# Moving the low part of one weight unit in four from GpSimd to VectorE, in the group loop of a hybrid SSD/Conformer/PEER block

## The chip, the cores and the metric

One core of a Trainium2 chip runs the whole program in one launch. The metric is the device time of that core in microseconds (us); before the change it is 2667.59 us, the median of three runs. The engines are TensorE (PE; its weight loads are listed apart as PEld), VectorE (DVE), ScalarE (ACT), GpSimd (POOL) and SyncE (SP, which issues DMAs here). Each has its own instruction queue and works through it in order; they meet only at semaphores.

## The reference, cut to what matters

```python
def mixer(u, w_in, ...):
    proj = u @ w_in                       # 272 rows (16 meta + 256) x 2048, times 2048 x 14368
    z, xbc, dt_raw, cf_in, gate_raw = jnp.split(proj, [...], axis=-1)
    xbc = jax.nn.silu(causal_dwconv(xbc, ssd_conv_w, ssd_conv_b))      # 4 taps
    ...
    y = ssd_chunked(...)                  # per head, 8 groups of 4 heads
    y = gated_rmsnorm(y, z, ssd_norm_w);  y_ssd = y @ ssd_out
    c = causal_dwconv(c_val * jax.nn.sigmoid(c_gate), cf_dw_w, cf_dw_b)  # 31 taps
    c = jax.nn.silu(layer_norm(c, cf_ln_g, cf_ln_b));  y_cf = c @ cf_out
    return (g_ssd * y_ssd + g_cf * y_cf) @ w_o

# h = LN(alpha*h + mixer(h));  h = LN(alpha*h + peer(h))
```

All arrays are float32. After the mixer, `peer` picks 16 of 16384 experts per token and head, gathers their rows from HBM and sums them.

## The kernel before

**Slabs and units.** Every weight matrix of the mixer is taken in slabs of 256 columns (`SW`), and each slab in four units (`UNITS`) of 4 x 128 rows. In this text the units are q0 to q3; q3 is "the fourth unit". A product in float32 precision is made of three matrix products on rounded numbers (fp32r): high weight times high activation, high times low, low times high (L464 to L466). So each unit goes through four engines: SP loads it into `raw[q]` (L307), ScalarE rounds it into `whi[q]` (the high part, L738), GpSimd subtracts, `wlo[q] = raw[q] - whi[q]` (the low part, L391, 128 x 1024 elements), and TensorE runs its 24 matmuls (`unit`). There is one buffer of each kind per unit number. So `whi[q]` is written again once TensorE has finished that unit in the slab before (`unit_done`), and `raw[q]` is loaded again once the low part has been made (`lo_ready`). `lo_ready` and `hi_ready` each count all units in order.

**Groups.** After one slab for dt come 8 groups of five slabs each: S1 the x columns (L791, short convolution), S2 the B and C columns, S3 the Conformer values, S4 z, S5 the Conformer gate. Group 0 is written out, 1 to 7 are a hardware loop on each engine. TensorE's order in a group is S1, S2, two small products (L517, L519), S3, transposes (L528 to L532), units q0 and q1 of S4, scores (L542), state (L547), units q2 and q3 of S4, the y products (L560, L561), S5, and a sum of squares. Then come 32 slabs of the branch outputs, 8 of `w_o`, 8 of the query weights, and the expert stage, where GpSimd issues the gathers.

**VectorE's order in group g.** `norm_glu` of the group before (L1100 to L1112, after ScalarE's L829), `rmask` (L1162, for L517), the taps 0 to 4 of the 31-tap convolution of the group before (first L1125, then L1130), `short_conv(g, 0)` (six L1145, reads PSUM), taps 5 to 12, `short_conv(g, 1)` (six L1145), `seg` (L1174), taps 13 to 18, L1188 to L1190 (read the transposes), taps 19 to 23, L1195, L1200, L1205, L1210 to L1215 (which releases the y products through `s_ready`), a wait for the y products, L1220, L1224, and taps 24 to 30. Each tap is two instructions. TensorE starts S3 only after `short_conv(g, 0)` (`conv_ready`), and VectorE starts `short_conv(g, 1)` only after ScalarE has made L791 of S2.

The order on each engine is written out by hand; no scheduler moves anything.

Of the kernel before, what the change touches and what calls it, by code (L numbers as in the profile page):

```python
# [31 lines left out]
SW = 256  # L32
# [16 lines left out]
UNITS = 4  # L49
# [9 lines left out]
UB = 4  # L59

# [3 lines left out]
def build(nc, A, out):  # L64
# [5 lines left out]
    with ExitStack() as ctx:  # L70
# [119 lines left out]
        hi_ready, lo_ready, unit_done = sem("hi_ready"), sem("lo_ready"), sem("unit_done")  # L190
# [87 lines left out]

        def settle(eng):


            eng.sem_inc(waited, 1)
# [3 lines left out]
        def _(sp):  # L286
# [14 lines left out]
            def load(s, w, at):  # L301

                for q in range(UNITS):
                    if not (isinstance(s, int) and s == 0):
                        sp.wait_ge(lo_ready, s * UNITS + (q + 1 - UNITS))
                        settle(sp)
                    sp.dma_start(raw[q][:, :, :], unit_rows(w, q, at, SW)).then_inc(raw_loaded[q], 16)  # L307

            def load_bc(s, g):

                for q in range(UNITS):
                    sp.wait_ge(lo_ready, s * UNITS + (q + 1 - UNITS))
# [23 lines left out]
            with sp.Fori(0, GROUPS) as g:  # L336
                load(g * 5 + S_GROUP, w_in, g * SW + OFF_XBC)
                load_bc(g * 5 + (S_GROUP + 1), g)
                load(g * 5 + (S_GROUP + 2), w_in, g * SW + OFF_VAL)
                load(g * 5 + (S_GROUP + 3), w_in, g * SW)  # L340
                load(g * 5 + (S_GROUP + 4), w_in, g * SW + OFF_CGATE)
            with sp.Fori(0, NS) as i:
# [16 lines left out]
            sp.wait_ge(lo_ready, S_END * UNITS)  # L359
# [10 lines left out]
        def _(pool):  # L370
# [17 lines left out]
            def low_parts(s, mine=range(UNITS)):  # L388
                for q in mine:
                    pool.wait_ge(hi_ready, s * UNITS + (q + 1))  # L390
                    pool.tensor_tensor(wlo[q][:, :, :], raw[q][:, :, :], f32(whi[q][:, :, :]), ALU.subtract).then_inc(  # L391
                        lo_ready, 1)

            with pool.Fori(0, S_WQ + 2) as s:
# [43 lines left out]
        def _(pe):  # L438
# [15 lines left out]
            def unit(s, q, bank0, act, tiles=2):  # L454

                pe.wait_ge(lo_ready, s * UNITS + (q + 1))
# [12 lines left out]
            def product(s, bank0, act, tiles=2):  # L469
                for q in range(UNITS):  # L470
                    unit(s, q, bank0, act, tiles)
# [17 lines left out]
            product(0, 0, h_all, tiles=1)  # L489
# [4 lines left out]
            product(S_GROUP, 0, h_all)  # L494
# [12 lines left out]
            def group(g, first=False):  # L507
                if not first:
                    pe.wait_ge(proj_copied, g * 5 + 3)
                    product(g * 5 + S_GROUP, 0, h_all)  # L510
                pe.wait_ge(proj_copied, g * 5 + 5)
                product(g * 5 + (S_GROUP + 1), 2, h_all)
# [9 lines left out]
                product(g * 5 + (S_GROUP + 2), 0, h_all)  # L522
# [12 lines left out]
                for q in range(2):  # L535
                    unit(g * 5 + (S_GROUP + 3), q, 2, h_seq)
# [13 lines left out]
                for q in range(2, UNITS):  # L550
                    unit(g * 5 + (S_GROUP + 3), q, 2, h_seq)
# [13 lines left out]
                product(g * 5 + (S_GROUP + 4), 2, h_all)  # L565
# [156 lines left out]
        def _(act):  # L722
# [7 lines left out]
            def high_parts(s, units=range(UNITS), bc=None):  # L730

                for q in units:
# [5 lines left out]
                    act.activation(whi[q][:, :, :], raw[q][:, :, :], ACT.Copy).then_inc(hi_ready, 1)  # L738

# [33 lines left out]
            high_parts(S_GROUP)  # L773
# [768 lines left out]
```

## Time and profile before

| what | value |
|---|---|
| median of 3 runs | 2667.59 us (2665.38 to 2673.48) |
| profiled execution | 2666.51 us, its span 2664.6 us, 1.9 us lie around it |
| mean granted TensorE clock | 0.942 |
| busy share of the span: PE, DVE, ACT, POOL | 80%, 58%, 27%, 58% |
| the eight groups | about 83 to 747 us of the span |
| period of a looped group | 85.35 us |

The profile is one execution. A timeline row has its start and length in us, the engine, the source line, the operation, what it writes and reads, how many like it follow each other, and in brackets how long the engine had been idle before it and what released it. Rows of the waits have the engine and line that waited, whom for, the total, the count and the longest. Rows of the windows give busy us and counts of each engine in a stretch, then the granted clock (PEclk, 1.00 is 2.4 GHz, 0.50 is 1.2 GHz), the DMA share and GB/s. A row's length runs from its start to its end and so has in it the time that an instruction is held up after its start. Looped groups repeat to a few hundredths of a us, so one is read: the one from 404.90 us.

### The profile page before, as it was taken

The page shows a single profiled execution, that of the slowest core. Times are in us where ns is not written, and L with a number is a line of the kernel's source. Part 1 is how long each engine was busy: PE and PEld are TensorE (multiplying, and loading weights), DVE is VectorE, ACT ScalarE, POOL GpSimd, SP SyncE. Part 2 cuts the span into 40 slices and gives each one's busy share as a digit, 9 for nine tenths or more (in the row PEclk, how much of TensorE's full clock was granted, in tenths as well). Part 3 has the DMA queues.
Part 4 walks back from the last instruction along what each step waited for, and adds up shares of the span by engine and source line. Part 5 has one row for each costly group of instructions (what it writes and reads, how often), then busy time and mean ns, then how long its engine had stood idle before and what let it go on. Part 6 is the DMA issues. An engine that isn't in the chain of part 4 may idle for free.

```text
span 2664.6 us, 33220 instructions
## 1 busy us (share of the span) xinstructions
PE 2139.4 (80%) x11222; PEld 1539.3 (58%) x11222; DVE 1532.6 (58%) x2197; ACT 709.9 (27%) x968; POOL 1538.7 (58%) x882
## 2 busy tenths in 40 slices
PE   3897888888869999998657888787777777777776
PEld 3887878888769999998533444342223222222222
DVE  6577789777981222213785665666444544444444
ACT  2443434434333665543202101110110100000000
POOL 3566667676665988876565566564444434343332
PEclk9998989998889999999879999899999999999998
DMA  4444434443443565664689999999999999999997
GB/s 150 142 127 126 119 106 138 126 133 104 125 127 111 181 189 182 183 219 150 252 352 398 393 400 406 378 414 382 419 422 421 422 421 422 421 422 421 422 422 307
DMA packets 283994, 736.50 MB, mean 276 GB/s; under 512 B 16948, under 2 KB 216324, under 8 KB 217348
## 3 DMA queue, kind: packets, MB, share of 16 engines
q0 software_dynamic: 73728, 536.90, 48.8%
q1 hardware_dynamic: 210196, 198.72, 24.5%
q8 instruction: 38, 0.62, 0.1%
q14 instruction: 32, 0.26, 0.0%
HBM read 733.46 MB, written 2.10 MB: 276 GB/s over the span
## 4 chain that ended last, share of the span: by engine, by line
DMA 30%; issue 29%; POOL 22%; PE 10%; DVE 8%; POOLq 1%; ACT 0%; DVEq 0%; SPq 0%; ACTq 0%
POOL wlo L391 21%; DMA mem_b<-in_peer_v,route 18%; DMA gain<-in_peer_u,route 9%; PE ps L707 6%; PE ps L464 1%; PE ps L466 1%; PE ps L465 1%; DVE gain L1503 1%; POOL mem_b L398 1%; DMA mem_a<-in_peer_u,route 1%; DVE mem_a L1412 1%; DMA mem_a<-in_peer_v,route 1%; DMA spare<-in_peer_u,route 1%; PE ps L694 0%; DVE mem_a L1421 0%
## 5 line engine op out<-in xcount | busy, mean ns | idle before, releaser
L707 PE MATMUL ps<-mem_b,rinv 128*128 128x512 f32 x1920 | 912.0, 621 | 324.1 <-DMA mem_b<-in_peer_v,route 234.3
L391 POOL TENSOR_TENSOR wlo<-raw_all,whi 128x1024 fp32r<-128x1024 f32 x356 | 935.6, 2639 | 402.8 <-ACT whi L738 401.4
L707 PEld LDWEIGHTS ps<-mem_b,rinv 128*128 128x128 f32 x1920 | 358.9, 196 | 858.9 <-issue 467.0
L464 PE MATMUL ps<-h_split,whi 128*128 128x272 f32 (+1 forms) x2064 | 618.3, 300 | 42.7 <-DVE mem_a L1145 31.6
L466 PE MATMUL ps<-h_split,wlo 128*128 128x272 f32 (+1 forms) x2064 | 603.0, 292 | 0.0
L465 PE MATMUL ps<-h_split,whi 128*128 128x272 f32 (+1 forms) x2064 | 602.4, 292 | 0.0
L398 POOL DMA_INDIRECT mem_b<-in_peer_v,route x248 | 276.6, 1115 | 493.2 <-PE ps L707 422.5
L738 ACT ACTIVATE whi<-raw_all 128x1024 fp32r<-128x1024 f32 x356 | 373.3, 1057 | 618.9 <-PE ps L466 604.9
L464 PEld LDWEIGHTS ps<-h_split,whi 128*128 128x128 f32 x2064 | 405.3, 196 | 58.6 <-POOL wlo L391 37.8
L1503 DVE CUSTOM_DVE_ANT_0 gain<-gain,rows 128x2048 f32<-128x2048 f32 x120 | 279.9, 2333 | 274.8 <-DMA gain<-in_peer_u,route 266.3
L465 PEld LDWEIGHTS ps<-h_split,whi 128*128 128x128 f32 x2064 | 404.6, 196 | 5.2 <-issue 4.8
L466 PEld LDWEIGHTS ps<-h_split,wlo 128*128 128x128 f32 x2064 | 404.7, 196 | 0.0
L945 ACT ACTIVATE rinv<-ident,route 128x128 f32<-128x128 f32 x240 | 90.3, 398 | 800.8 <-PE ps L707 706.8
L1130 DVE SCALAR_TENSOR_TENSOR gain<-mem_a,cfw,gain 128x256 f32 (+11 forms) x480 | 251.8, 594 | 0.0
L1503 DVE CUSTOM_DVE_ANT_0 spare<-spare,rows 128x2048 f32<-128x2048 f32 x60 | 140.0, 2333 | 145.3 <-DMA spare<-in_peer_u,route 145.3
L1503 DVE CUSTOM_DVE_ANT_0 mem_a<-mem_a,rows 128x2048 f32<-128x2048 f32 x60 | 137.5, 2291 | 126.6 <-DMA mem_a<-in_peer_u,route 126.6
L398 POOL DMA_INDIRECT gain<-in_peer_u,route x124 | 153.1, 1235 | 62.4 <-issue 35.0
L464 PE MATMUL ps<-ym_split,whi 128*128 128x256 f32 x512 | 146.8, 287 | 20.9 <-DVE rows L1245 20.9
L465 PE MATMUL ps<-ym_split,whi 128*128 128x256 f32 x512 | 146.0, 285 | 0.0
L466 PE MATMUL ps<-ym_split,wlo 128*128 128x256 f32 x512 | 145.9, 285 | 0.0
L398 POOL DMA_INDIRECT mem_a<-in_peer_u,route x62 | 72.1, 1163 | 97.6 <-DVE route L1503 67.8
L464 PEld LDWEIGHTS ps<-ym_split,whi 128*128 128x128 f32 x512 | 99.4, 194 | 21.1 <-DVE rows L1245 21.1
(250 smaller groups left out, 2001.6 us busy)
## 6 DMA issues: line engine op xcount, KB each, us to landing
raw_all<-in_w_in SPq DMA_DIRECT2D x196, 512.0 KB, 3.6
raw_all<-in_w_in SPq DMA_DIRECT2D x64, 256.0 KB, 3.0
raw_all<-in_ssd_out SPq DMA_DIRECT2D x32, 512.0 KB, 3.4
raw_all<-in_cf_out SPq DMA_DIRECT2D x32, 512.0 KB, 3.3
raw_all<-in_w_o SPq DMA_DIRECT2D x32, 512.0 KB, 3.4
raw_all<-in_peer_wq SPq DMA_DIRECT2D x32, 512.0 KB, 14.6
mem_b<-in_peer_v,route POOLq DMA_INDIRECT x248, 15.3
rows<-in_x SPq DMA_DIRECT2D x2, 1024.0 KB, 8.8
```

The source lines that it names most:

```text
L391: pool.tensor_tensor(wlo[q][:, :, :], raw[q][:, :, :], f32(whi[q][:, :, :]), ALU.subtract).then_inc(lo_ready, 1)
L398: pool.indirect_dma_start(dst, None, table, bass.IndirectOffsetOnAxis(ap=index, axis=0)).then_inc(landed, 16)
L464: pe.matmul(o, w_hi, hi, start=(k == 0), stop=False)
L465: pe.matmul(o, w_hi, lo, start=False, stop=False)
L466: last = pe.matmul(o, w_lo, hi, start=False, stop=(k == KT - 1))
L707: last = pe.matmul(v_bank(tile_v, c), diag[b], vbuf[b][:, c * 512:(c + 1) * 512], start=False, stop=False, skip_group_check=True)
L738: act.activation(whi[q][:, :, :], raw[q][:, :, :], ACT.Copy).then_inc(hi_ready, 1)
L945: act.activation(diag[k % 4], ident[:, :], ACT.Copy, scale=wgt[:, 1 - par, k:k + 1]).then_inc(diag_ready, 1)
L1130: ins = dve.scalar_tensor_tensor(o, gsig[:, u, t0 - back:L - back], w, o, ALU.mult, ALU.add)
L1412: done(dve.tensor_tensor(hot[:, tt, :, :], partf[:, s, tt, :].unsqueeze(3).to_broadcast([P, n, TOPK, TOPK]), iota16[:, :].unsqueeze(1).uns ...
L1503: dve.tensor_tensor_reduce(ubuf[b], ubuf[b], rows[:, tile_u, :], 1.0, 0.0, ALU.mult, ALU.add, dots[:, par, k:k + 1]).then_inc(u_used, 1)
```

## The change

In the 40 slabs of the groups, VectorE makes the low part of q3, and GpSimd those of q0 to q2. The dt slab and all slabs after the groups stay with GpSimd alone. `lo_ready` becomes four semaphores, one per unit, so that TensorE and SP wait for the unit that they need. VectorE makes the low part of S1 ahead of `norm_glu`, of S2 behind `short_conv(g, 0)`, of S3 behind `seg`, of S4 behind L1190, and of S5 behind L1215, ahead of the wait for the y products. `BY_DMA` is empty, so the code for a third way (a negated copy on ScalarE and an accumulating DMA) issues nothing. ScalarE's last group and SP's first group are written out of their loops with the same instructions.

```diff
+BY_DMA = ()
+BY_DVE = (3,)
...
-        hi_ready, lo_ready, unit_done = sem("hi_ready"), sem("lo_ready"), sem("unit_done")
+        hi_ready, neg_ready, unit_done = sem("hi_ready"), sem("neg_ready"), sem("unit_done")
+        lo_ready = [sem(f"lo_ready{i}") for i in range(UNITS)]
...
+        def low_done(eng, s, q, stage):
+            if q in BY_DMA and stage == "group":
+                eng.wait_ge(lo_landed[q], s * 16 + (16 - 16 * S_GROUP))
+            else:
+                eng.wait_ge(lo_ready[q], s + (1 - 5 * GROUPS * (q in BY_DMA and stage == "late")))
...
-                        sp.wait_ge(lo_ready, s * UNITS + (q + 1 - UNITS))
+                        low_done(sp, s - 1, q, before)
...
-            with pool.Fori(0, S_WQ + 2) as s:
+            low_parts(0)
+            with pool.Fori(S_GROUP, S_SSD) as s:
+                for q in range(UNITS):
+                    if q in BY_DMA:
+                        add_raw(s, q)
+                    elif q not in BY_DVE:
+                        low_parts(s, (q,))
+            with pool.Fori(S_SSD, S_WQ + 2) as s:
                 low_parts(s)
...
-                pe.wait_ge(lo_ready, s * UNITS + (q + 1))
+                low_done(pe, s, q, stage)
...
+            def low_part(s, q):
+                dve.wait_ge(hi_ready, s * UNITS + (q + 1))
+                dve.tensor_tensor(wlo[q][:, :, :], raw[q][:, :, :], f32(whi[q][:, :, :]), ALU.subtract).then_inc(
+                    lo_ready[q], 1)
...
+                s = g * 5 + S_GROUP
+                low_parts(s)
                 if not first:
                     norm_glu(g - 1)
...
                 short_conv(g, 0)
+                low_parts(s + 1)
                 last_taps(5, 13)
...
                 last.then_inc(seg_ready, 1)
+                low_parts(s + 2)
                 last_taps(13, 19)
...
                                   ALU.mult).then_inc(xtm_ready, 1)
+                low_parts(s + 3)
                 last_taps(19, 24)
...
                     s_ready, 1)
 
+                low_parts(s + 4)
                 dve.wait_ge(y_done, g + 1)
```

VectorE at the end of `short_conv(g, 0)` in the looped groups, before the change (ISA rows are what waits or computes an address ahead of an instruction; the last row is tap 5):

```order
L1095 REGISTER_ALU
L1145 ISA [waits vec_step]
L1145 SCALAR_TENSOR_TENSOR mem_a<-ps,convw,mem_a 128x269
L1130 ISA [waits vec_step]
L1130 SCALAR_TENSOR_TENSOR gain<-mem_a,cfw,gain 128x256
```

The same place now (L1186 is the old L1145, L1171 the old L1130, L1148 is new):

```order
L1127 REGISTER_ALU
L1186 ISA [waits vec_step]
L1186 SCALAR_TENSOR_TENSOR mem_a<-ps,convw,mem_a 128x269
L1147 ISA
L1148 TENSOR_TENSOR wlo<-raw_all,whi 128x1024 [waits hi_ready]
L1171 ISA [waits vec_step]
L1171 SCALAR_TENSOR_TENSOR gain<-mem_a,cfw,gain 128x256
```

The low part of S2's q3 stands behind all six instructions of `short_conv(g, 0)` and ahead of tap 5; TensorE's fourth unit of S2 now waits for it.

GpSimd's loop over the slabs before the change:

```order
L394 ISA
L391 TENSOR_TENSOR wlo<-raw_all,whi 128x1024 [waits hi_ready]
L390 REGISTER_ALU
L391 TENSOR_TENSOR wlo<-raw_all,whi 128x1024 [waits hi_ready]
L390 REGISTER_ALU
L391 TENSOR_TENSOR wlo<-raw_all,whi 128x1024 [waits hi_ready]
L390 REGISTER_ALU
L391 TENSOR_TENSOR wlo<-raw_all,whi 128x1024 [waits hi_ready]
L394 REGISTER_ALU
L394 COMPARE_AND_BRANCH
```

Its loop over the 40 slabs of the groups now (L408 is the old L391):

```order
L417 ISA
L408 TENSOR_TENSOR wlo<-raw_all,whi 128x1024 [waits hi_ready]
L407 REGISTER_ALU
L408 TENSOR_TENSOR wlo<-raw_all,whi 128x1024 [waits hi_ready]
L407 REGISTER_ALU
L408 TENSOR_TENSOR wlo<-raw_all,whi 128x1024 [waits hi_ready]
L417 REGISTER_ALU
L417 COMPARE_AND_BRANCH
```

One of the four subtractions per slab is gone from GpSimd, 40 in all, and 40 stand on VectorE.

## Rows read from the trace of the kernel before

**Rows 1.** Windows, looped groups: busy us (count) by engine, PEclk, DMA, GB/s

```profile
300.00:500.00 200.00, 173.44 (x1307) 168.08 (x1305) 158.15 (x233) 84.03 (x99) 134.87 (x48) 0.91 0.42 121
```

**Rows 2.** Waits of PE between 75 and 830 us: total us, times, longest

```profile
PE ps L560 <- DVE mem_a L1215: 55.9, 8, 9.0
PE ps L464 <- DVE mem_a L1145: 31.6, 7, 4.5
```

**Rows 3.** Timeline of DVE through one looped group: start, length, engine, line

```profile
404.90 1.75 DVE L1100 RECIPROCAL rinv<-rinv 128x256 f32<-128x256 f32 x1 [10.00 <-ACT rinv L829]
...
414.54 2.92 DVE L1112 TENSOR_TENSOR mem_a<-mem_a 128x544 f32<-128x544 f32 x1
417.38 3.48 DVE L1162 TENSOR_TENSOR rows<-ident,cs 32x512 f32<-32x512 f32 x2
420.79 4.95 DVE L1125 TENSOR_SCALAR gain<-mem_a,cfw,pcol 128x256 f32 x2
425.67 3.24 DVE L1130 SCALAR_TENSOR_TENSOR gain<-mem_a,cfw,gain 128x256 f32 x8
428.84 2.51 DVE L1145 SCALAR_TENSOR_TENSOR mem_a<-ps,convw,mem_a 128x271 f32<-128x271 f32 x6
...
442.13 9.73 DVE L1130 SCALAR_TENSOR_TENSOR gain<-mem_a,cfw,gain 128x256 f32 x12
...
462.62 5.57 DVE L1205 TENSOR_TENSOR rows<-rows,mem_a 128x512 f32<-128x512 f32 x2
...
473.17 0.87 DVE L1220 SCALAR_TENSOR_TENSOR v<-mem_a,dcol,ps 128x256 f32<-128x256 f32 x2 [3.65 <-PE ps L561]
...
490.25 1.75 DVE L1100 RECIPROCAL rinv<-rinv 128x256 f32<-128x256 f32 x1 [10.00 <-ACT rinv L829]
```

**Rows 4.** Timeline of POOL in the same group

```profile
414.21 2.66 POOL L391 TENSOR_TENSOR wlo<-raw_all,whi 128x1024 fp32r<-128x1024 f32 x1 [0.71 <-ACT whi L738]
417.16 2.55 POOL L391 TENSOR_TENSOR wlo<-raw_all,whi 128x1024 fp32r<-128x1024 f32 x1 [0.29 <-ACT whi L738]
420.19 5.41 POOL L391 TENSOR_TENSOR wlo<-raw_all,whi 128x1024 fp32r<-128x1024 f32 x2 [0.47 <-ACT whi L738]
426.29 4.83 POOL L391 TENSOR_TENSOR wlo<-raw_all,whi 128x1024 fp32r<-128x1024 f32 x1 [0.69 <-ACT whi L738]
...
454.67 12.97 POOL L391 TENSOR_TENSOR wlo<-raw_all,whi 128x1024 fp32r<-128x1024 f32 x4 [3.48 <-ACT whi L738]
```

**Rows 5.** Timeline of DVE where POOL does nothing: same instructions undisturbed

```profile
750.03 0.72 DVE L1112 TENSOR_TENSOR mem_a<-mem_a 128x544 f32<-128x544 f32 x1
750.78 0.73 DVE L1125 TENSOR_SCALAR gain<-mem_a,cfw,pcol 128x256 f32<-128x256 f32 x2
```

**Rows 6.** Timeline of POOL and DVE around a long instruction with two inputs

```profile
873.53 2.40 POOL L391 TENSOR_TENSOR wlo<-raw_all,whi 128x1024 fp32r<-128x1024 f32 x1 [0.48 <-ACT whi L738]
...
874.18 6.03 DVE L1257 TENSOR_TENSOR gain<-gain,rinv 128x4096 f32<-128x4096 f32 x1
```

**Rows 7.** Timeline of POOL beside taps on DVE, after the groups

```profile
752.81 12.73 POOL L391 TENSOR_TENSOR wlo<-raw_all,whi 128x1024 fp32r<-128x1024 f32 x5 [7.32 <-ACT whi L738]
```

**Rows 8.** Timeline of ACT: rounding released by the unit PE just finished

```profile
422.07 1.06 ACT L738 ACTIVATE whi<-raw_all 128x1024 fp32r<-128x1024 f32 x1 [1.96 <-PE ps L466]
425.16 1.06 ACT L738 ACTIVATE whi<-raw_all 128x1024 fp32r<-128x1024 f32 x1 [2.02 <-PE ps L466]
```

**Rows 9.** Windows: PE after its wait for L1145, columns as rows 1

```profile
434.00:435.00 1.00, 1.00 (x6) 1.00 (x6) 1.00 (x4) 0.00 (x0) 0.00 (x0) 0.50 0.34 119
435.00:436.00 1.00, 1.00 (x10) 1.00 (x9) 1.00 (x3) 0.00 (x0) 0.00 (x0) 0.99 0.00 0
```

**Rows 10.** DMA view, 404 to 490 us: issues, KB each, median us to landing

```profile
raw_all<-in_w_in SPq DMA_DIRECT2D x16, 512.0 KB, 3.6
```

**Rows 11.** Waits of PE between 60 and 130 us (group 0)

```profile
PE ps L501 <- DVE mem_a L1087: 6.3, 1, 6.3
...
PE ps L560 <- DVE mem_a L1215: 2.0, 1, 2.0
```

More of the change, by code:

```diff
@@ L335, in _, with load_group @@
                                  d2[u:u + 1, :].to_broadcast([HD, KT])).then_inc(param_loaded, 16)
[L336 to L337 removed]
+            def load_group(g, before="group"):
+                load(g * 5 + S_GROUP, w_in, g * SW + OFF_XBC, before)
                 load_bc(g * 5 + (S_GROUP + 1), g)
[L339 to L342, printed above, removed]
+                load(g * 5 + (S_GROUP + 2), w_in, g * SW + OFF_VAL, "group")
+                load(g * 5 + (S_GROUP + 3), w_in, g * SW, "group")
+                load(g * 5 + (S_GROUP + 4), w_in, g * SW + OFF_CGATE, "group")
+            load_group(0, "first")
+            with sp.Fori(1, GROUPS) as g:
+                load_group(g)
+            load(S_SSD, w_in, OFF_GSSD, "group")
+            load(S_SSD + 1, ssd_out, 0)
+            with sp.Fori(1, NS) as i:
                 load(i * 2 + S_SSD, w_in, i * SW + OFF_GSSD)
@@ L535, in group @@
                 for q in range(2):
-                    unit(g * 5 + (S_GROUP + 3), q, 2, h_seq)
+                    unit(g * 5 + (S_GROUP + 3), q, 2, h_seq, stage="group")
                 pe.wait_ge(seg_ready, g + 1)
@@ L550, in group @@
                 for q in range(2, UNITS):
-                    unit(g * 5 + (S_GROUP + 3), q, 2, h_seq)
+                    unit(g * 5 + (S_GROUP + 3), q, 2, h_seq, stage="group")
                 pe.wait_ge(mt_ready, g + 1)
@@ L728, in _, with high_parts @@
             act.nop().then_inc(sc_copied, 2)
-            def high_parts(s, units=range(UNITS), bc=None):
+            def high_parts(s, units=range(UNITS), bc=None, negated=False):
                 for q in units:
@@ L784, in _, with group @@
             act.activation(edec[:, :], T1[:, 6 * HEADS:7 * HEADS], ACT.Copy).then_inc(tabs_copied, 1)
-            def group(g, first=False):
+            def group(g, first=False, last=False):
                 s = g * 5 + S_GROUP
-                high_parts(s + 1, (3,) if first else range(UNITS), bc=g)
+                high_parts(s + 1, (3,) if first else range(UNITS), bc=g, negated=True)
                 def newest_tap(i, tile):
@@ L831, in _ @@
             group(0, True)
-            with act.Fori(1, GROUPS) as g:
+            with act.Fori(1, GROUPS - 1) as g:
                 group(g)
+            group(GROUPS - 1, last=True)
             def sig_pair(i, base, s0, middle=lambda: None):
```

55 lines of the change are left out of this document (33 added, 22 removed).

## The prediction, made before the changed kernel was run

> **What bounds the kernel now.** The change acts in the groups alone, so I read those. The windows come first: in the looped groups no engine is busy all the time, TensorE for 173 of 200 us at a granted clock of 0.91, VectorE for 158, GpSimd for 135 [rows 1]. Then TensorE's waits, to see for whom it is idle: 55.9 us for L1215 and 31.6 us for L1145, both on VectorE, and next to nothing for GpSimd's low parts [rows 2]. Then VectorE's timeline: from L1100 at 404.90 to 469.52 it never stops (L1220 starts at 473.17 after 3.65 idle us), which is 64.6 of the group's 85.35 us (404.90 to 490.25) [rows 3]. The other 20.7 us are the y products, S5, the sum of squares and ScalarE's L829, at whose end VectorE has sat idle for 10.0 us [rows 3]. So the loop is closed by VectorE's 64.6 us, and GpSimd can only matter through it.
>
> It does. L1112 takes 2.92 us in the group and 0.72 where GpSimd rests, the two L1125 take 4.95 against 0.73 [rows 3, 5]. Each of these stands beside a low part of 2.4 to 2.9 us on GpSimd [rows 4]: the two engines take turns at something that both need. L1145, which reads PSUM, is not held up: six take 2.51 us while the part issued at 426.29 runs [rows 3, 4]. That part shows the other side. It takes 4.83 us instead of 2.4, since it waits until the eight L1130 have ended at 428.91 and then goes beside L1145 [rows 3, 4]. So a part either takes its turn between two VectorE instructions, which costs VectorE about 2.15 us (L1112: 2.92 - 0.72 = 2.2), or waits the run out and costs nothing. Both happen: the first of the four from 454.67 waits out a run of taps too (12.97 us for four that need 9.6), while five parts in 12.73 us beside taps of the same kind took turns all the time [rows 4, 7]. In the 64.6 us stand 16 parts, and by the same comparison 14 of them hold VectorE up.
>
> **The change, part by part.** The price of a low part on VectorE: L1257 is a two-input instruction of 4096 elements. It ends at 880.21, GpSimd's part ahead of it at 875.93, so 4.28 us for 4096 and an estimate of 1.1 us for 1024 [rows 6]. Bounds: below 0.7 (L1112 with 544 elements), above 3.3 if it must first sit out a whole part of GpSimd. I take 1.1 and add turns where the walk below meets one.
>
> S1's and S5's part cost nothing. S1's stands ahead of L1100, in the 10.0 idle us; S5's stands behind L1215, where VectorE waits 3.65 us for the y products anyway [rows 3]. If that cover were gone each would cost 1.1 us. Three are left on the path: S2, S3, S4, together 3.3 us per group. Removed from beside the path are GpSimd's fourth parts: that of S2 (issued 414.21) held up L1112, that of S3 (426.29) nobody, those of S4 and S5 one instruction each, so three turns or 6.4 us. That balance of +3.1 us would be all, if nobody else moved. I walk the group to see what moves.
>
> Stretch A, to the end of S2's low part. VectorE is through with L1112 at 415.2 instead of 417.4, then two L1162 (0.6 each, an estimate from L1112's 0.72 for a few more elements, each starting 0.08 before the last one's end) and two L1125 (0.65): 417.1. The three parts of S3 come at 417.16, 420.19 and about 423.2, released by S2's units on TensorE, which nothing has moved [rows 4]. Eight taps take 3.2 us, L1145 2.4, the low part 1.1: 423.8 undisturbed. Three turns make it 430.25, two or three parts waiting or running beside L1145 make it 428.1. Before, L1145 ended at 431.35 [rows 3]. **Gain 1.1 or 3.2 us.** I take 3.2, as a part in exactly this run of taps waited before [rows 3, 4].
>
> TensorE loses there. It wants q3 of S2 at 422.07, when its third unit is through, and used to be done at 425.16 [rows 8], after which it ran L517 and L519 and waited 4.5 us (31.6 / 7 [rows 2]) until L1145 ended at 431.35: 1.8 us for the two. Now q3 comes at about 428. The unit, 3.1 us at full clock, and L517 and L519 lie behind that wait instead of ahead of it, 4.9 us. After the old wait the clock stayed at 0.50 until 435, 3.5 us [rows 9], which costs the same 1.7 us as before. So S3 starts 6.6 us (3.1 + 1.8 + 1.7) behind VectorE's low part; before it started with the end of L1145. TensorE had about 5 us in hand at the transposes (an estimate: 431.35 + 12.3 for S3 + 1.7 for the clock + 1.3 for the transposes is 446.7, and L1188 reads them at 451.86), and this uses them up. I count 0.5 us of wait for `short_conv(g, 1)`: ScalarE has its columns copied 6.8 us behind the low part (4.8 for the unit, 1.06 to round, 0.9 to copy), and VectorE is there after 16 taps of 0.4 us.
>
> Stretch B, from there to L1188. Before: 20.5 us (431.35 to 451.86), of which 4.9 are turns in the twelve taps (9.73 us against 12 x 0.4) [rows 3], so 15.6 without. Now 15.6 + 1.1 + 0.5, and S3 being 6.6 us late on TensorE puts S4's parts on GpSimd just beside S3's low part and the taps: a turn of 1.7 on the low part, 2.2 on the first tap, and 2.15 more if the third takes its turn. 21.1 or 23.3 us. **Loss 0.6 or 2.8 us.** I take 2.8, since parts arriving in these twelve taps took turns before.
>
> Stretch C, L1188 to L1215. Three parts of S5 instead of four beside L1200 and L1205 (four instructions, the last two 5.57 us against 1.3 [rows 3]), so -2.1, and +1.1 for S4's low part, with 0.3 kept for scores that come late. **Gain 0.7 us.**
>
> Sum: 3.2 - 2.8 + 0.7 = 1.1 us per group, between -1.0 (1.1 - 2.8 + 0.7) and +3.3 (3.2 - 0.6 + 0.7). Times seven: 7.7 us, between -7 and +23.
>
> SP is moved too: its in-order queue stands at q3 of S2 until 428, with the loads of S3's fourth and S4's first three units behind it. They land about 3.6 us after issue and then every 2.2 us [rows 10]: 431.7 for S3's fourth, which ScalarE can round only from 433 on. No cost.
>
> Group 0 has no taps, so TensorE bounds it. It waited 6.3 us for L1087 ahead of L501 [rows 11]. Now q3 of S1 also waits for that, plus 1.1 for the low part, and takes 4.9 us, mostly in half clock, none of it hidden: +6, less 2 for one turn fewer in the chain that ends with L1087, less 1.7 for S2's first unit, which is now at full clock. The 2.0 us wait for L1215 at its end [rows 11] shrinks by 0 to 2. I take 2 us lost, 0 to 5.
>
> After the groups nothing changes. 7.7 - 2 = 5.7 us gained: 2666.5 (the span of 2664.6 plus 1.9) becomes 2660.8. Against the median, 1.1 us above the profiled execution, it is 2661.9. I say **2661 us**.
>
> Which rule decides a turn, the traces leave open. The Trainium skill, in "SBUF — State Buffer", section "Who interferes with whom", has an exclusive lock that whoever issues first holds for the whole instruction, with the other engine fully blocked. By that rule a waiting part would get the port at the end of the current instruction and never wait out eight; the trace agrees at L1112 and disagrees at 426.29, and taken strictly it gives the second rival's time, about 2676.
>
> **The rivals.** (1) *GpSimd's parts wait runs out more often.* With a quarter fewer parts, VectorE is more often in an unbroken run when one comes, as at 426.29 and 454.67. Then A gives 3.2, B loses 0.6 only, and C loses one more turn (2.1): 3.3 to 5.4 us per group, 23 to 38 less 2: 2630 to 2646, middle 2642. Against it: rows 7, where no part waits.
> (2) *Strict turns, and TensorE late* (the other side). Each part takes a turn at the next instruction. A gives 1.1, B loses 2.8, C gains 0.7: -1.0 per group, -7 in all, and -2 to -3 in group 0: 2676. If the clock stays low for one more stretch of 3.5 us after the longer wait, TensorE's transposes come after VectorE wants them, 0.5 to 1 us more per group: 2680. It decides from the point at which TensorE's lateness behind S2's q3 (6.6 us) exceeds what it had in hand (5) plus what A and B have made VectorE later.
> (3) *It does nothing there.* The turns merely move: each removed part is replaced by a longer exposure of another, and the three low parts eat the rest. 0 per group, -2: 2668.
>
> **How the numbers follow.** This kernel's measurement cannot tell less than 0.3%, 8 us, from no change: faster is below 2659.6, slower above 2675.6. The forecast (2652 to 2668) 0.40, of which 0.12 lie below 2659.6; rival 1 0.28; rival 2 0.19, of which 0.02 stay below 2675.6; rival 3 0.13. Faster: 0.12 + 0.28 = 0.40. Slower: 0.17. Same: 0.28 + 0.13 + 0.02 = 0.43. The range leaves out the lower half of rival 1 and the end of rival 2: 2640 to 2678.
>
> **What the profile will show.** A low part on VectorE near 1.2 us, or 3.2 with a turn. L1112's successor at 0.7 us. VectorE's stretch from L1100's to L1215's successor at 63.5 us instead of 64.6, and the period at 84.3. TensorE waiting for VectorE's low part at the fourth unit of S2, 6 us seven times, and no longer for the short convolution. Three instead of four long instructions among L1200 and L1205. Group 0 longer by 2 us. I am wrong if TensorE stays busy through S2, if VectorE's stretch is shorter than 61.5 us (rival 1), or if the transposes or `short_conv(g, 1)` show waits of over 1 us for TensorE (rival 2).

## The result, and the profile of the changed kernel

The changed kernel takes 2635.36 us (median of 4 runs, 2629.18 to 2646.15), the kernel before on the same chip 2669.12 us (4 runs): a ratio of 0.988, 95% interval 0.984 to 0.992. That is 34 us or 1.2% faster, and below the range of the prediction (2640 to 2678). The profiled execution took 2638.63 us, its span 2636.7 us.

The windows of the changed kernel, same columns and stretch as [rows 1]. GpSimd makes 38 parts instead of 48 in 200 us and is busy for as long (134.89 us against 134.87), since its time has its waits in it:

```profile
300.00:500.00 200.00, 178.78 (x1361) 172.12 (x1360) 164.75 (x273) 87.75 (x103) 134.89 (x38) 0.95 0.45 128
```

TensorE's waits between 75 and 830 us, as [rows 2]. The wait for the short convolution (31.6 us) is gone, the forecast wait for VectorE's low part has come, but with 28.2 us and not with 6 us seven times:

```profile
PE ps L589 <- DVE mem_a L1261: 55.4, 8, 8.0
PE ps L493 <- DVE wlo L1148: 28.2, 8, 8.8
```

VectorE's timeline through the group that starts at 395.80 us, as [rows 3]. Every instruction from L1144 to the first L1186 now has its undisturbed length. The low part is L1148:

```profile
395.80 1.75 DVE L1132 RECIPROCAL rinv<-rinv 128x256 f32<-128x256 f32 x1 [1.97 <-ACT rinv L860]
...
405.43 0.72 DVE L1144 TENSOR_TENSOR mem_a<-mem_a 128x544 f32<-128x544 f32 x1
406.06 1.27 DVE L1205 TENSOR_TENSOR rows<-ident,cs 32x512 f32<-32x512 f32 x2
407.26 0.72 DVE L1166 TENSOR_SCALAR gain<-mem_a,cfw,pcol 128x256 f32 x2
407.91 3.24 DVE L1171 SCALAR_TENSOR_TENSOR gain<-mem_a,cfw,gain 128x256 f32 x8
411.08 2.51 DVE L1186 SCALAR_TENSOR_TENSOR mem_a<-ps,convw,mem_a 128x271 f32<-128x271 f32 x6
413.52 1.20 DVE L1148 TENSOR_TENSOR wlo<-raw_all,whi 128x1024 fp32r<-128x1024 f32 x1
...
426.13 3.23 DVE L1148 TENSOR_TENSOR wlo<-raw_all,whi 128x1024 fp32r<-128x1024 f32 x1
429.28 9.11 DVE L1171 SCALAR_TENSOR_TENSOR gain<-mem_a,cfw,gain 128x256 f32 x12
438.31 0.74 DVE L1233 TENSOR_TENSOR rows<-ps,tm 128x256 f32<-128x256 f32 x2
...
445.12 5.20 DVE L1246 TENSOR_TENSOR rows<-rows,mem_a 128x512 f32<-128x512 f32 x2
450.24 3.43 DVE L1251 TENSOR_TENSOR rows<-rows,mem_a 128x512 f32<-128x512 f32 x2
...
454.58 0.42 DVE L1261 TENSOR_TENSOR mem_a<-mem_a,ps 128x256 f32<-128x256 f32 x1
```

The stretch from L1132 to L1261 is 59.2 us (395.80 to 455.00); it was 64.6. The same group on GpSimd, as [rows 4]. Three parts from 408.05 on, which need 2.4 us each:

```profile
402.00 2.39 POOL L408 TENSOR_TENSOR wlo<-raw_all,whi 128x1024 fp32r<-128x1024 f32 x1 [0.28 <-ACT whi L767]
408.05 5.36 POOL L408 TENSOR_TENSOR wlo<-raw_all,whi 128x1024 fp32r<-128x1024 f32 x1 [3.66 <-ACT whi L767]
413.36 9.95 POOL L408 TENSOR_TENSOR wlo<-raw_all,whi 128x1024 fp32r<-128x1024 f32 x1
423.27 2.40 POOL L408 TENSOR_TENSOR wlo<-raw_all,whi 128x1024 fp32r<-128x1024 f32 x1
425.88 2.40 POOL L408 TENSOR_TENSOR wlo<-raw_all,whi 128x1024 fp32r<-128x1024 f32 x1 [0.20 <-ACT whi L767]
```

The first, issued at 408.05, waits 3.0 us (5.36 less 2.40), until the taps end; the second, issued at 413.36, waits 7.5 us, through the low part and the 16 instructions of taps 5 to 12; the third, issued at 423.27, goes beside instructions that read PSUM. None of the three holds VectorE up.

It is not so in every group. Of the seven looped groups six last 79.6 to 80.9 us, and one, from 227.80, lasts 88.3 (before: 85.35). Up to the taps the two are alike to a hundredth of a us, and the part comes 0.14 us behind the start of the first L1171 in both. But here it takes its turn, and so do the next two. First VectorE, then GpSimd:

```profile
238.66 0.67 DVE L1205 TENSOR_TENSOR rows<-ident,cs 32x512 f32<-32x512 f32 x1
239.26 0.72 DVE L1166 TENSOR_SCALAR gain<-mem_a,cfw,pcol 128x256 f32 x2
239.91 9.60 DVE L1171 SCALAR_TENSOR_TENSOR gain<-mem_a,cfw,gain 128x256 f32 x8
249.44 2.52 DVE L1186 SCALAR_TENSOR_TENSOR mem_a<-ps,convw,mem_a 128x271 f32<-128x271 f32 x6
```

```profile
240.05 2.59 POOL L408 TENSOR_TENSOR wlo<-raw_all,whi 128x1024 fp32r<-128x1024 f32 x1 [3.66 <-ACT whi L767]
243.08 2.48 POOL L408 TENSOR_TENSOR wlo<-raw_all,whi 128x1024 fp32r<-128x1024 f32 x1 [0.44 <-ACT whi L767]
246.10 2.34 POOL L408 TENSOR_TENSOR wlo<-raw_all,whi 128x1024 fp32r<-128x1024 f32 x1 [0.54 <-ACT whi L767]
```

I call such a group *turned* and the other kind *held*; the words go by the part that meets taps 0 to 4, in stretch A below. One more or fewer turned group is about 8 us. That could make the wide spread of this kernel's runs (17 us), but only one of them has a trace, so it is not shown.

### The profile page after: what moved, and what is told of

Read it like the earlier page. It is cut to its first block, busy times and chain, and to the rows that moved or that the text cites. A ratio compares the mean times of both kernels' runs of the same rounds, so it can differ in the third digit from the quotient of the medians.

```text
span 2636.7 us, 32725 instructions
## 1 busy us (share of the span) xinstructions
PE 2127.1 (81%) x11222; PEld 1526.5 (58%) x11222; DVE 1529.2 (58%) x2237; ACT 709.8 (27%) x968; POOL 1493.6 (57%) x842
## 4 chain that ended last, share of the span: by engine, by line
DMA 30%; issue 29%; POOL 20%; PE 11%; DVE 8%; POOLq 1%; ACT 0%; DVEq 0%; SPq 0%; ACTq 0%
DMA mem_b<-in_peer_v,route 21%; POOL wlo L408 18%; DMA gain<-in_peer_u,route 6%; PE ps L736 6%; DMA mem_a<-in_peer_u,route 2%; PE ps L493 1%; PE ps L495 1%; PE ps L494 1%; POOL mem_b L427 1%; DVE mem_a L1459 1%; DMA mem_a<-in_peer_v,route 1%; PE ps L723 1%; POOL gain L427 1%; DVE gain L1550 1%; DVE mem_a L1550 0%
## 5 line engine op out<-in xcount | busy, mean ns | idle before, releaser
L408 POOL TENSOR_TENSOR wlo<-raw_all,whi 128x1024 fp32r<-128x1024 f32 x316 | 887.6, 2821 | 421.2 <-ACT whi L767 420.5
L493 PE MATMUL ps<-h_split,whi 128*128 128x272 f32 (+1 forms) x2064 | 613.6, 297 | 39.8 <-DVE wlo L1148 28.2
L1550 DVE CUSTOM_DVE_ANT_0 gain<-gain,rows 128x2048 f32<-128x2048 f32 x120 | 285.6, 2381 | 265.2 <-DMA gain<-in_peer_u,route 265.2
L493 PEld LDWEIGHTS ps<-h_split,whi 128*128 128x128 f32 x2064 | 399.2, 193 | 58.0 <-DVE wlo L1148 29.9
L494 PEld LDWEIGHTS ps<-h_split,whi 128*128 128x128 f32 x2064 | 398.7, 193 | 5.2 <-issue 4.8
L495 PEld LDWEIGHTS ps<-h_split,wlo 128*128 128x128 f32 x2064 | 399.0, 193 | 0.0
L1171 DVE SCALAR_TENSOR_TENSOR gain<-mem_a,cfw,gain 128x256 f32 (+11 forms) x480 | 259.6, 611 | 0.0
L493 PE MATMUL ps<-ym_split,whi 128*128 128x256 f32 x512 | 146.8, 287 | 20.9 <-DVE rows L1292 20.9
```

What stands on the lines that cost most here:

```text
L493: pe.matmul(o, w_hi, hi, start=(k == 0), stop=False)
L494: pe.matmul(o, w_hi, lo, start=False, stop=False)
L495: last = pe.matmul(o, w_lo, hi, start=False, stop=(k == KT - 1))
L1171: ins = dve.scalar_tensor_tensor(o, gsig[:, u, t0 - back:L - back], w, o, ALU.mult, ALU.add)
L1550: dve.tensor_tensor_reduce(ubuf[b], ubuf[b], rows[:, tile_u, :], 1.0, 0.0, ALU.mult, ALU.add, dots[:, par, k:k + 1]).then_inc(u_used, 1)
```

## The experiments

All stretches below are read from VectorE's timeline of each kernel. A runs from the start of the reciprocal at the head of the group (the old L1100) to the end of S2's low part, or of `short_conv(g, 0)` where the low part stands ahead of that; B from there to the first instruction that reads the transposes. Ratios are to the kernel before on the same chip, with 95% intervals.

| kernel | us | ratio | A | B | period, mean of 7 |
|---|---|---|---|---|---|
| before | 2665 to 2671 | 1 | 26.45 | 20.5 | 85.5 |
| changed, held / turned | 2635.4 | 0.988 | 18.9 / 25.3 | 23.4 / 24.6 | 81.4 |
| all_gpsimd | 2666.3 | 1.000 | 26.45 | 20.5 | 85.4 |
| s2_only | 2658.6 | 0.996 | 18.9 / 25.3 | 26.3 | 85.2 |
| all_but_s2 | 2662.0 | 0.998 | 26.5 | 20.1 | 85.0 |
| s2_s3_s4 | 2650.3 | 0.994 | 18.9 / 25.3 | 23.4 | 83.6 |
| rmask_early | 2677.3 | 1.004 | 24.5 | 24.2 | 87.0 |
| half_shift | 2624.0 | 0.984 | 18.35 | 23.15 | 79.5 |
| s2_early | 2662.3 | 0.997 | 18.9 | 23.0 to 29.5 | 84.6 |
| half_s2_early | 2623.1 | 0.982 | 18.35 | 23.1 | 79.4 |
| low_before_taps | 2643.1 | 0.991 | 24.2 | 19.7 | 82.3 |
| split2, split3 | 2639.6, 2640.1 | 0.990 | 24.3 | 19.5 | 82.2 |
| low_before_glu | 2643.7 | 0.990 | 24.6 | 19.6 | 82.3 |
| low_then_quarter | 2626.1 | 0.984 | 17.9 / 24.4 | 23.1 / 19.3 | 79.4 |
| low_then_rmask | 2624.7 | 0.984 | 20.4 | 20.9 | 79.7 |
| taps_reversed | 2682.5 | 1.005 | 25.2 | 24.3 | 88.0 |

### Which of the moved parts brings the gain

**all_gpsimd**: `BY_DVE = ()`.

> The changed code with BY_DVE empty: GpSimd makes all four low parts again, but the four semaphores, the split loops of SP, GpSimd and ScalarE stay. Every theory in which the gain comes from who makes the low part expects the time of the kernel before, 2669 us within 4. If the separate semaphores or the split loops were worth something by themselves, it would lie nearer to 2635.

2666.29 us, ratio 1.000 (0.999 to 1.001). Semaphores and loops are worth nothing.

The next three give single parts back to GpSimd, whose loop is written out by slab:

```diff
-BY_DVE = (3,)
+BY_DVE = ((), (3,), (), (), ())          # s2_only
+BY_DVE = ((3,), (), (3,), (3,), (3,))    # all_but_s2
+BY_DVE = ((), (3,), (3,), (3,), ())      # s2_s3_s4
...
-                    elif q not in BY_DVE:
-                        low_parts(s, (q,))
+                        if q not in BY_DVE[j]:
+                            low_parts(g * 5 + (S_GROUP + j), (q,))
```

> VectorE makes q3 of S2 alone, GpSimd all others. Theory (one held run): the gain of stretch A, 7.5 us in each group in which both of GpSimd's parts wait, comes from the one part of S2 that no longer holds up the product before the taps, so that the next part of GpSimd comes with the run of taps already going. Stretch A keeps its 18.9 us, VectorE loses no 3.23 us to S3's low part and gets back about 1 us of turns in stretch C: 2630 to 2645 us, stretch A 18 to 20 us. Rival (fewer parts): each part removed is worth one turn of about 2.15 us less 1.2 us; one of five gives a fifth to a third of the 33 us: 2658 to 2664 us, with stretch A near 25 us.

2658.61 us, ratio 0.996 (0.995 to 0.998). Stretch A is held (18.9 us) in five looped groups, turned in one and 21.0 us in the first, where the part waits too but the low part meets a turn (3.27 us): S2's part alone does bring the gain of A. But in the five groups B (26.3 us on average; 23.4 to 23.6 in the other two) takes most of it back, since S4's four parts and S3's fourth now meet taps 13 to 18. VectorE's timeline shows 15.54 us for the twelve instructions of them, five turns, where the changed kernel has 9.11 and a low part of 3.23:

```profile
435.00 15.54 DVE L1170 SCALAR_TENSOR_TENSOR gain<-mem_a,cfw,gain 128x256 f32 x12
```

> VectorE makes q3 of S1, S3, S4 and S5, GpSimd that of S2. One held run: GpSimd's fourth part of S2 takes its turn at the product ahead of the taps again (2.9 us instead of 0.72), the run of taps starts 2.2 us later with a part already there, and stretch A is back at 25 to 26.5 us; what is left is 1 us from S4 and S5 less 1.2 us or more for S3's low part: 2664 to 2676 us. Fewer parts: four fifths of the gain, 2640 to 2648 us.

2662.01 us, ratio 0.998 (0.997 to 0.999), 2 us under the range of the first theory. As that theory had it, A stays at 26.5 us. VectorE's timeline at the head of a group shows the same turns as [rows 3]:

```profile
409.81 2.92 DVE L1143 TENSOR_TENSOR mem_a<-mem_a 128x544 f32<-128x544 f32 x1
412.66 3.48 DVE L1204 TENSOR_TENSOR rows<-ident,cs 32x512 f32<-32x512 f32 x2
416.07 4.94 DVE L1165 TENSOR_SCALAR gain<-mem_a,cfw,pcol 128x256 f32 x2
```

Alone the two halves gain 9.9 and 6.5 us, together 34. Neither theory gets that: S2's part takes the turns out of A, and only with S3's and S4's fourth part off GpSimd too does B not fill up with them.

> The changed kernel with q3 of S1 and S5 given back to GpSimd. Theory (the low parts on VectorE ahead of norm_glu and behind L1215 lie in idle time and cost nothing, and of what they take from GpSimd only S5's part held VectorE up): stretches A and B as in the changed kernel, stretch C 0 to 2.1 us longer, 2630 to 2650 us. Rival (GpSimd's parts of S1 and S2 come earlier where it has one part less, and this sets how they meet the taps): stretch A changes sides, above 2655 us.

2650.30 us, ratio 0.994 (0.992 to 0.996). A and B are those of the changed kernel (one group turned here too), but for the first looped group, where A is 21.0 us. Stretch C, from the first read of the transposes to the end of L1261, is 18.85 us against 16.7, one turn more. The rest of the group is as long as it was (21.2 us on average against 21.3), so S1's and S5's low parts on VectorE cost nothing that can be seen. The two together on GpSimd cost 15 us, just over the top of what the theory allowed.

### What decides between held and turned

**rmask_early**: both `rmask` instructions go ahead of `norm_glu`. **half_shift**: only one does. **s2_early** and **half_s2_early**: the low part of S2 goes to right behind tap 4, in the changed kernel and in half_shift.

```diff
+                rmask_part(0)            # rmask_early: rmask_part(1) too
                 if not first:
                     norm_glu(g - 1)
-                for c in range(2):
...
+                rmask_part(1).then_inc(r_ready, 1)
                 last_taps(0, 5)
+                low_parts(s + 1)         # s2_early, half_s2_early
                 short_conv(g, 0)
-                low_parts(s + 1)
```

> The changed kernel with rmask (two instructions, 1.33 us) moved ahead of norm_glu, into the time in which VectorE waits for ScalarE. The run of taps starts 1.33 us sooner, while GpSimd's first part of S3 comes at the same time, so it comes 1.5 us into the run and not 0.14 us. If a part that comes once the run is well going always waits it out: all seven groups near 78.5 to 79.5 us, 2635 less 7 x 1.33 less up to one 8.7 us group, 2618 to 2627 us, and the runs closer together than 2629 to 2646. If what decided it was the place 0.14 us behind the start of a tap, and a later arrival takes its turn: stretch A 25 us in most groups, 2660 to 2680 us.

2677.33 us, ratio 1.004 (1.002 to 1.006): two instructions moved into idle time make it slower than before. All seven groups are turned. The taps start only 0.83 us sooner, as the first now waits 0.28 us for the product ahead of it, and the part comes 0.16 to 0.19 us into tap 2.

> One of the two rmask instructions is moved ahead of norm_glu: the taps start 0.67 us sooner than in the changed kernel, and GpSimd's first part of S3 comes 0.02 us into the first instruction of tap 2. Theory (the place inside the tap decides): it waits the run out, periods near 80.0 us, 2622 to 2632 us. Rival (which tap it meets decides): in tap 2 it takes its turn as in rmask_early, periods 86 to 88 us, 2670 to 2680 us.

2624.01 us, ratio 0.984 (0.981 to 0.986), all groups held. The forecast time is right, its reason is not: the taps start 0.59 us sooner, and the part comes 0.34 us into the second instruction of tap 1, not 0.02 us into tap 2. A place late in an instruction waits as well.

> The low part of S2's q3 moves from behind short_conv(g, 0) to ahead of it, right behind tap 4. Nothing moves ahead of the taps, so GpSimd's first part meets them as in the changed kernel. TensorE gets q3 2.5 us sooner, and its wait of 28.2 us over the groups nearly goes (0 to 8 us). If TensorE's lateness behind the low part was what stretch B lost, VectorE's short_conv(g, 1) starts up to 0.6 us sooner and S3's low part meets GpSimd otherwise: 0 to 1 us per group, 2626 to 2636 us. If the low part now lets GpSimd's waiting part in between tap 4 and itself (a gap in front of it), stretch A grows by 2.2 us per group: 2645 to 2655 us.

2662.26 us, ratio 0.997 (0.994 to 1.000), runs from 2639 to 2671. A is held throughout, but in five of seven groups a later part, the fourth from the taps on, comes 0.25 us into tap 9, takes its turn there, and B has 28.3 to 29.5 us; in the other two a part at the same place waits, and B has 23.0 and 23.4. I had feared a gap in front of the low part; it was another part at another place.

> half_shift with the low part of S2's q3 moved from behind short_conv(g, 0) to right behind tap 4, so that TensorE gets it 2.5 us sooner. With the parts of S3 held as in half_shift: stretch A 18.3 us, and stretch B 23.1 less up to the 4.8 us that TensorE's lateness cost in rmask_early against low_before_taps, periods 75 to 79 us, 2593 to 2624 us. If the second part, which then comes just as tap 5 starts, takes its turn as in most groups of s2_early, stretch B is 28 to 29.5 us and the time 2650 to 2665 us.

2623.14 us, ratio 0.982 (0.981 to 0.984), all groups held, no better than half_shift within the measurement. B stays at 23.1 us. In four groups, that from 386.14 among them, TensorE has the low part in time and waits for GpSimd's second part instead (1.7 us), after the first two have taken 14.65 us; in the other three the second part goes in at once and holds up tap 5, the third takes its turn behind it, and B is 23.0 to 23.1 us as well:

```profile
398.40 14.65 POOL L408 TENSOR_TENSOR wlo<-raw_all,whi 128x1024 fp32r<-128x1024 f32 x2 [3.66 <-ACT whi L767]
```

**low_before_taps**: `rmask` ahead of `norm_glu`, S2's low part between `norm_glu` and the taps.

```diff
+                for c in range(2):
...
                 if not first:
                     norm_glu(g - 1)
+                low_parts(s + 1)
                 last_taps(0, 5)
                 short_conv(g, 0)
-                low_parts(s + 1)
```

> rmask is moved ahead of norm_glu (1.33 us sooner) and the low part of S2's q3 from behind short_conv(g, 0) to between norm_glu and the taps (1.2 us, or 1.1 to the next start). The taps then start 0.2 us sooner than in the changed kernel, and GpSimd's first part of S3 comes 0.34 us into a tap of the same pair (tap 1) instead of 0.14 us. TensorE no longer waits at q3 of S2 (28.2 us over the groups). Theory (the place inside the tap decides: up to about 0.14 waits, from 0.16 on it takes its turn): stretch A 25 us in all groups, 2665 to 2680 us. Rival (which tap it meets decides: in tap 1 a part waits, in taps 2 to 4 and 13 to 17 it takes its turn): parts wait in all groups, 2612 to 2628 us.

2643.09 us, ratio 0.991 (0.989 to 0.993). All groups are turned, in tap 1, where parts wait in the changed kernel, so the tap met does not decide alone; the time came out below the forecast since I had not counted TensorE. It is the cleanest price of that: against rmask_early, also turned throughout, A is nearly the same (24.2 and 24.5), B falls from 24.2 to 19.7 us, and TensorE's wait for VectorE's low part, in the waits of the two kernels (rmask_early first), from 60.6 to 20.4 us:

```profile
PE ps L493 <- DVE wlo L1148: 60.6, 8, 8.7
```

```profile
PE ps L493 <- DVE wlo L1148: 20.4, 8, 8.6
```

**split2, split3**: the product ahead of the taps in two or three instructions, which only delays the taps.

```diff
-                dve.tensor_tensor(gsig[:, :, :], gsig[:, :, :], vraw[:, :, :], ALU.mult)
+                dve.tensor_tensor(gsig[:, 0, :], gsig[:, 0, :], vraw[:, 0, :], ALU.mult)
+                dve.tensor_tensor(gsig[:, 1, :], gsig[:, 1, :], vraw[:, 1, :], ALU.mult)
```

> low_before_taps with one instruction more: the product ahead of the taps (544 elements, 0.72 us, the next starts 0.63 after it) is written as two of 272, which start about 0.35 apart. All it does is to start the taps 0.06 us later, so that GpSimd's first part of S3 comes 0.14 to 0.15 us into tap 1 and not 0.20 us. Theory (which of the two engines gets its way is decided by some hundredths of a us at the moment at which the part is requested): the part waits the run out in most groups, stretch A falls from 24.2 to 18.5 to 19.5 us, and the longer program is the faster one: 2600 to 2625 us. Rival (moving the low part ahead of the taps itself is what made the parts take their turns): 24.3 us in stretch A and 2643 to 2646 us.

2639.63 us, 0.990 (0.988 to 0.993). The part now meets tap 1 at 0.11 to 0.14 us, where six of seven parts wait in the changed kernel, and takes its turn seven times of seven. To the hundredth of a us that a trace gives, that refutes the theory of the place inside the tap.

> As split2 with one instruction more, three of 272, 136 and 136 elements: the taps start 0.13 us later than in low_before_taps, and the part comes 0.07 to 0.08 us into tap 1. If any place up to 0.14 waits, as the theory would have it: stretch A 18.5 to 19.5 us in all groups, 2600 to 2620 us. If there is only a narrow window at 0.13 to 0.14: stretch A 24.3 us, 2643 to 2647 us.

2640.11 us, 0.990 (0.987 to 0.992). The part comes at 0.05 to 0.07 us; turned in all seven groups.

**taps_reversed**: taps 30 down to 1 behind tap 0 (`back = KF - at if at else 0`).

> The changed kernel with the order of the taps behind tap 0 turned round: 30 down to 1 (the later ones have 242 to 255 elements instead of 256, and start at other offsets). The stages keep their count of instructions. Theory (place in time): nothing but some 0.01 us per tap changes, and the time is that of the changed kernel, 2625 to 2646 us. Rival (which tap it is decides, whatever the moment; so far every part that met one of taps 24 to 30 waited, and nearly every one that met taps 13 to 17 took its turn): the parts at S4 now meet taps 18 to 13 and those at the end of the group taps 7 to 1, and each waiting or turn changes sides there: S3's parts at the front always wait, no group is long, and the end of the group loses 2 us per turn: 2600 to 2630 us if the front counts, up to 2660 if the end does.

2682.47 us, ratio 1.005 (1.003 to 1.007). Again turned in all seven, six of them at 0.11 to 0.14 us into tap 1's place. Both expectations miss; that S3's parts would wait is just wrong. It speaks for the instructions of the run mattering, and not their times alone.

**low_before_glu**: low_before_taps with the low part one instruction earlier.

> low_before_taps with the low part of S2's q3 one instruction earlier, ahead of the product before the taps and not right ahead of the taps. The taps and the part of S3 meet as in low_before_taps (0.20 us into tap 1). If a low part that stands right ahead of the taps is what lets GpSimd in: stretch A 18.5 to 19.5 us, 2600 to 2620 us. If not: stretch A 24.2 us, 2640 to 2646 us.

2643.67 us, 0.990 (0.988 to 0.992), turned in all seven. That does not clear the low part right ahead of the taps, as the forecast would have it: the first tap waits 0.28 us for the product, the taps start later, and the part comes 0.14 to 0.16 us into the second instruction of tap 0, not into tap 1; in low_then_rmask, below, a part in tap 0 takes its turn with an `rmask` ahead too. By then the kernels stood thus: with an `rmask` instruction right ahead of the taps, in their old order, the part that meets them waited in 39 of 42 groups, all in tap 1 (changed, s2_only, s2_s3_s4: 6 of 7 each; s2_early, half_shift, half_s2_early: 7 each); without one it took its turn in 35 of 35. Only 21 of these 35 are in tap 1 (low_before_taps, split2, split3); in rmask_early the part meets tap 2, here tap 0.

**low_then_quarter, low_then_rmask**: low_before_taps with a quarter of one `rmask` instruction, or a whole one, put back behind the low part.

```diff
+                rmask_part(0)
+                rmask_part(1, 0, 3)                            # not in low_then_rmask
                 if not first:
                     norm_glu(g - 1)
+                low_parts(s + 1)
+                rmask_part(1, 3, 1).then_inc(r_ready, 1)       # low_then_rmask: rmask_part(1)
                 last_taps(0, 5)
```

> As low_then_rmask, but only a quarter of the second rmask instruction (one head, 32 x 128, about 0.2 us) stays between the low part and the taps. The taps start 0.1 us later than in the changed kernel and the part comes 0.0 to 0.05 us into tap 1. If rmask right ahead of the taps is what makes the part wait: stretch A 18.6 to 19.2 us, 2595 to 2625 us. If not, stretch A 24.4 us, 2641 to 2646 us.

2626.07 us, ratio 0.984 (0.982 to 0.986), where low_before_taps has 0.991: 17 us less for a 0.27 us instruction at another place. Six of seven groups are held. VectorE's timeline of one of them, and then GpSimd's:

```profile
478.10 1.22 DVE L1148 TENSOR_TENSOR wlo<-raw_all,whi 128x1024 fp32r<-128x1024 f32 x1
479.23 0.27 DVE L1200 TENSOR_TENSOR rows<-ident,cs 32x128 f32<-32x128 f32 x1
479.44 0.72 DVE L1166 TENSOR_SCALAR gain<-mem_a,cfw,pcol 128x256 f32 x2
480.08 3.24 DVE L1171 SCALAR_TENSOR_TENSOR gain<-mem_a,cfw,gain 128x256 f32 x8
```

```profile
480.08 10.36 POOL L408 TENSOR_TENSOR wlo<-raw_all,whi 128x1024 fp32r<-128x1024 f32 x3 [3.66 <-ACT whi L767]
```

The same stretch of low_before_taps, without that instruction. The same eight tap instructions take three times as long:

```profile
406.55 1.22 DVE L1148 TENSOR_TENSOR wlo<-raw_all,whi 128x1024 fp32r<-128x1024 f32 x1
407.68 0.73 DVE L1166 TENSOR_SCALAR gain<-mem_a,cfw,pcol 128x256 f32 x2
408.33 9.72 DVE L1171 SCALAR_TENSOR_TENSOR gain<-mem_a,cfw,gain 128x256 f32 x8
```

> In the six kernels in which an instruction of rmask stands right ahead of the taps (and the taps are in their old order) the part that meets them waited in 39 of 42 groups, in the five without it took its turn in all 35. Here the low part of S2's q3 goes ahead of the taps as in low_before_taps, but one of the two rmask instructions stays between it and the taps (the other is ahead of norm_glu). The taps start 0.5 us later than in the changed kernel, so that the part meets the first instruction of tap 0. If rmask right ahead of the taps is what makes the part wait: stretch A 19 to 19.6 us, stretch B 19.4 to 23 us, 2600 to 2625 us. If not, stretch A 24.8 us, 2645 to 2650 us.

2624.65 us, ratio 0.984 (0.982 to 0.986). The part comes 0.25 us into the first instruction of tap 0 and takes one turn there in all groups, the second waits: A is 20.4 us, between the two forecasts. So with `rmask` right ahead of the taps a part that comes at tap 1 waits (six of seven in low_then_quarter), and one that comes in tap 0 does not.

That is a rule of thumb for this run of taps: read off eleven kernels, and borne out by one of the two that were forecast with it. Its best pair is the changed kernel and split2, where the part comes at the same 0.14 us into the same instruction and waits with the `rmask` ahead and takes its turn without it. In low_then_quarter the part comes within 0.02 us of the start of tap 1, where it comes in no kernel without `rmask`, so there the place is not ruled out. It is no more than that, and the cause is open. taps_reversed has the `rmask` ahead of its taps and is turned all the same. And behind the groups, where the last taps are written out and no `rmask` stands ahead of them, the part that meets tap 2 takes its turn in 14 of the 17 kernels and is held in the other three (rmask_early, split2, low_before_glu). In before it comes 0.19 us into the second instruction of tap 2 and takes 2.55 us; in low_before_glu it comes at the same 0.19 us and takes 24.44. The runs also show that a held A is worth less than it looks: low_then_quarter gains 6.3 us in A and pays 3.8 in B (23.1 against 19.3 in its own turned group), as the held parts push later ones onto S3's low part and taps 13 to 18.

## Why the prediction was wrong

- **What bounds the kernel.** Right: TensorE's and GpSimd's counts hardly matter, the period follows VectorE's stretch.
- **Price of a low part on VectorE, 1.1 us.** Right: 1.20 us long undisturbed, 1.13 to the next start, and 3.23 where it meets a turn (bounds 0.7 and 3.3).
- **Stretch A: the step that failed.** I wrote a gain of "1.1 or 3.2 us" and took 3.2, "two or three parts waiting or running beside L1145 make it 428.1". It gained 7.5 us in six groups (26.45 to 18.92) and 1.2 in the seventh (25.3). The walk's own line "423.8 undisturbed" was the true case: 423.8 is 18.9 us behind 404.90. I let even waiting parts cost 4.3 us there (428.1 less 423.8, two turns), against my own reading that a waiting part costs nothing. It does cost VectorE nothing, and the one behind it can wait too, through the low part and the 16 instructions of taps 5 to 12. VectorE's whole stretch is 59.2 us, under the 61.5 us that I had named as a sign of rival 1. Of the walk's start every number held: in the changed kernel L1144 has 0.72, L1205 1.27, L1166 0.72.
- **Stretch B.** I took a loss of 2.8 us; 2.9 on average of the held groups (23.4 against 20.5). The turn on S3's low part and two in taps 13 to 18 came as written in three of the six held groups; in the other three the low part takes 1.27 us and three turns fall into the taps. TensorE's lateness, of which I let 0.5 us reach VectorE, is 4.5 us where A is turned (rmask_early against low_before_taps) and nothing that can be seen where it is held (half_s2_early against half_shift: B 23.1 in both, though there other waits and turns take its place). TensorE's wait for the low part is 2.8 us per looped group (28.2 less 8.8 in group 0, over seven), not 6: 1.8 or 1.9 in a held group, where the low part comes 4.3 us sooner than I had it (18.9 behind the reciprocal and not 23.2), and 8.2 in the turned one. The granted clock in the windows is 0.95 where it was 0.91 in [rows 1].
- **Stretch C.** A gain of 0.7 forecast; 1.0 found (17.7 to 16.7). Three long instructions instead of four, as forecast.
- **The rest of the group** had no term. It is 0.5 us longer on average (20.77 to 21.3 us); why is open.
- **Group 0.** I had 2 us lost; 0.7 were gained (the first looped group starts at 147.12 instead of 147.81). I counted TensorE's 6.3 us wait for L1087 and overlooked one in the same view, 4.1 us for GpSimd's low part. Both are gone, for one wait of 8.8 us. TensorE's waits there before and after, then the same stretch of the changed kernel:

```profile
PE ps L464 <- POOL wlo L391: 4.1, 1, 4.1
```

```profile
PE ps L493 <- DVE wlo L1148: 8.8, 1, 8.8
```

- **The sum.** 1.1 us per group forecast, 4.1 found (28.8 over seven), 0.7 for group 0, less 1.6 lost after the groups (1918.35 to 1919.95): 27.9 us of span, 2664.6 to 2636.7.
- **The rivals.** Rival 1 had the mechanism, parts that wait runs out, and a range that holds the time (2630 to 2646), at a chance of 0.28. Its terms were not those found: against the held groups it gained 4.3 us too little in A, lost 2.3 too little in B, and allowed for one more turn saved in C (2.1), which was not. That its time fits is in part luck. I spoke against it with [rows 7], where no part waits, though [rows 4] showed one that waits in the very run of taps that mattered; rows 4 were the nearer ones. Rival 2's rule of strict turns is what the seventh group, rmask_early and taps_reversed follow, and the two kernels that are turned throughout with TensorE late have 2677 and 2682 us, where it said 2676 to 2680. So the change put the kernel between two rivals, and which one a looped group follows went, in tap 1 and with the taps in their old order, with whether an `rmask` instruction happens to stand ahead of them.
- **The rule of the second rival.** The part at 240.05 got in about 0.2 us later (2.59 less 2.40), at the end of the tap instruction it met; those at 408.05 and 413.36 were kept out for 2.96 and 7.55 us. The Trainium skill, in "SBUF — State Buffer", section "Who interferes with whom", has an exclusive pair that whoever issues first holds for the whole instruction; by that rule, the trace agrees at 240.05 and disagrees at 408.05. The same section says that a VectorE instruction with at most one SBUF input, outside the two-port modes, does not contend with GpSimd. The six L1186 at 411.08, with one input from PSUM, took 2.51 us while the part issued at 408.05 ran, and the trace agrees.

## What to carry to other kernels

Where VectorE and GpSimd share work in SBUF, count turns, not busy time: here one GpSimd instruction of 2.4 us costs VectorE 2.15 us if it takes its turn and nothing if it waits out a run, so VectorE, which needs 1.2 us for the same work, can be the cheaper place. Price such a change as two states for each run of short instructions, not as a mean of them, and look at every looped group, since a single one does not show the other state. Then try small moves of what stands ahead of the run: one `rmask` instruction moved took 11 us more off this kernel (2624 us), and moving both gave away 42.

## What the runs showed of the chip that I had not expected

- A waiting GpSimd instruction can be kept out for very long. The longest is in split2, behind the groups, where nothing but taps stands on VectorE for 23 us: one part took 24.51 us, so it waited about 22 us (24.51 less 2.40). On GpSimd's timeline:

```profile
729.60 24.51 POOL L408 TENSOR_TENSOR wlo<-raw_all,whi 128x1024 fp32r<-128x1024 f32 x1 [7.78 <-ACT whi L767]
```

- Whether it is kept out is decided when it comes. In all kernels here, no part that had been passed over once in a run of taps got in before the run's end; the others got in at the next boundary, at most 0.36 us after they came.
- The same program at the same hundredth of a us can go either way, group by group, and one group more or less is 8 to 9 us, half of the 17 us by which the executions of the changed kernel differ.
